# Level totals and decayed keys of a chunked linear recurrence: VectorE in place of GpSimd

**Profile.** The page is one execution under the profiler, slowest core; times in us unless marked ns, Lnnn a source line. Parts: engine busy times, 40 slices in busy tenths (PEclk is TensorE's granted clock), DMA queues, the critical chain, the costliest instruction groups (busy, mean ns, idle before and its releaser), DMA issues.

```text
span 1546.3 us, 30601 instructions
## 1 busy us (share of the span) xinstructions
PE 1506.5 (97%) x12010; PEld 1426.3 (92%) x12010; DVE 1129.9 (73%) x2135; ACT 829.7 (54%) x1593; POOL 126.0 (8%) x159
## 2 busy tenths in 40 slices
PE   8999999999999999999999999999999999999997
PEld 7998778998999999999999987899889999999996
DVE  7893778765576786887779757878555868769865
ACT  7446655575454535545764565446645545354653
POOL 1230123000100000000003100330000000000000
PEclk9999999999999999999999999999999999999998
DMA  6645654453444132235543467345435521303562
GB/s 222 201 148 172 250 197 128 151 178 97 138 150 136 42 100 92 80 126 184 184 141 126 159 230 256 115 144 164 157 96 163 150 82 58 134 29 110 177 215 80
DMA packets 76331, 222.78 MB, mean 144 GB/s; under 512 B 7923, under 2 KB 25715, under 8 KB 76060
## 3 DMA queue, kind: packets, MB, share of 16 engines
q1 hardware_dynamic: 76188, 220.81, 43.8%
HBM read 208.97 MB, written 14.44 MB: 144 GB/s over the span
## 4 chain that ended last, share of the span: by engine, by line
PE 74%; DVE 15%; issue 4%; ACT 3%; DMA 3%; SPq 1%; DVEq 0%; ACTq 0%
PE ps L1260 51%; PE ps L1315 8%; PE ps L1257 5%; DVE w_rest L1642 3%; PE ps L1519 1%; PE ps L1506 1%; PE ps L1534 1%; DVE sc L2002 1%; DMA kc<-kcT 1%; DMA w_raw<-w 1%; DVE w_rest L1676 1%; ACT w_high L865 1%; PE ps L1362 1%; DVE h_rest L1848 1%; DVE norm_every L1798 1%
## 5 line engine op out<-in xcount | busy, mean ns | idle before, releaser
L1260 PE MATMUL ps<-h_high,w_rest 128*128 128x320 f32 (+1 forms) x1888 | 567.8, 301 | 2.9 <-DVE w_rest L1642 1.2
L1260 PE MATMUL ps<-h_high,w_high 128*128 128x320 f32 (+1 forms) x1888 | 558.2, 296 | 0.0
L1260 PE MATMUL ps<-h_rest,w_high 128*128 128x320 f32 (+1 forms) x1888 | 558.2, 296 | 0.0
L1642 DVE TENSOR_TENSOR w_rest<-w_raw,w_high 128x1024 fp32r<-128x1024 f32 x300 | 372.6, 1252 | 31.8 <-ACT w_high L865 30.6
L865 ACT ACTIVATE w_high<-w_raw 128x1024 fp32r<-128x1024 f32 x303 | 316.1, 1051 | 111.9 <-PE ps L1260 74.6
L1260 PEld LDWEIGHTS ps<-h_high,w_rest 128*128 128x128 f32 x1888 | 358.0, 190 | 18.6 <-issue 10.9
L1260 PEld LDWEIGHTS ps<-h_rest,w_high 128*128 128x128 f32 x1888 | 358.3, 190 | 0.5
L1260 PEld LDWEIGHTS ps<-h_high,w_high 128*128 128x128 f32 x1888 | 358.2, 190 | 0.0
L1260 PE MATMUL ps<-u_high,w_rest 128*128 128x320 f32 (+1 forms) x512 | 153.4, 300 | 0.0
L1260 PE MATMUL ps<-u_high,w_high 128*128 128x320 f32 (+1 forms) x512 | 151.6, 296 | 0.0
L1260 PE MATMUL ps<-u_rest,w_high 128*128 128x320 f32 (+1 forms) x512 | 151.5, 296 | 0.0
(11 more groups left out here) (269 smaller groups left out, 2568.2 us busy)
## 6 DMA issues: line engine op xcount, KB each, us to landing
w_raw<-w SPq DMA_DIRECT2D x336, 512.0 KB, 3.6
kc<-kcT SPq DMA_DIRECT2D x16, 512.0 KB, 8.4
vc<-vc SPq DMA_DIRECT2D x16, 512.0 KB, 6.9
s_in<-s SPq DMA_DIRECT2D x8, 512.0 KB, 6.6
ss<-s_in SPq DMA_DIRECT2D x8, 512.0 KB, 6.2
bias<-rel_scratch SPq DMA_DIRECT2D x8, 512.0 KB, 5.3
rel_scratch<-rel_row SPq DMA_DIRECT2D x1, 2560.0 KB, 12.8
bias<-rel_scratch SPq DMA_DIRECT2D x8, 256.0 KB, 5.2
```

The source lines that it names most:

```text
L1260: last = pe.matmul(ps[:, bank, 0:n], wt[:, slot, c, :], xt[:, c, :], **flags)
L1642: V.tensor_tensor(wlo[:, v % RING], raw[:, v % RING], whi[:, v % RING].bitcast(F32), ALU.subtract).then_inc(S["w_lo_d"], 1)
```

**Timings so far.**

| what | value |
|---|---|
| time, median of 3 | 1548.93 us |
| the profiled execution: its time, its span | 1548.08 us, 1546.3 us |
| TensorE (PE) busy | 1506.5 us, 97% |
| VectorE (DVE) busy | 1129.9 us, 73% |
| ScalarE (ACT) busy | 829.7 us, 54% |
| GpSimd (POOL) busy | 126.0 us, 8%, 159 instructions |
| granted clock of TensorE | 0.996 |
| L1642, 300 weight rests on VectorE | 372.6 us, mean 1252 ns |

**Computes.**

```python
def step(state, inp):                       # one chunk of the recurrence
    qc, kc, vc, gc = inp                    # gc = log of the forget gate f
    b = jnp.cumsum(gc, axis=2)
    diff = b[:, :, :, None, :] - b[:, :, None, :, :]
    decay = jnp.exp(jnp.where(causal[:, :, None], diff, NEG_INF))
    scores = jnp.einsum('bhtsk,bhsk->bhts', qc[:, :, :, None, :] * decay, kc)
    out = (jnp.einsum('bhts,bhsv->bhtv', scores, vc)
           + jnp.einsum('bhtk,bhkv->bhtv', qc * jnp.exp(b), state))
    b_last = b[:, :, -1:, :]
    state = (jnp.exp(b_last[:, :, 0, :, None]) * state
             + jnp.einsum('bhsk,bhsv->bhkv', kc * jnp.exp(b_last - b), vc))
    return state, out
```

**Change tried.** The step `lev` of GpSimd is gone. Its totals and its keys are made by VectorE, inside VectorE's own step `lev`: the totals ahead of its wait for TensorE's scores, the keys behind the last mask copy. Operations, shapes and semaphores are the same.

```diff
--- before.py
+++ after.py
@@ -792,27 +792,6 @@
                 V.tensor_tensor(wlo[:, v % RING], raw[:, v % RING], whi[:, v % RING].bitcast(F32),
                                 ALU.subtract).then_inc(S["w_lo_p"], 1)
 
-            def lev(l, h, G, g):
-
-                k = 2 * l + h
-                for lv in ((1, 2), (3, 4), (5, 6), (7,))[G]:
-                    if lv == 1:
-                        if h and g == 0:
-                            pool.wait_ge(S["s_out0"], 32 * l + 32)
-                        pool.wait_ge(S["f_set"], 4 * k + 2 * g + 2)
-                    else:
-                        pool.wait_ge(S[f"t_up{g}"], 7 * k + lv - 1)
-                    _, n, _, f = level_of(h, lv, g)
-                    V.tensor_tensor(tot(h, lv)[:, heads[g], 0:n], f[:, :, :, 0], f[:, :, :, 1], ALU.mult).then_inc(S[f"t_up{g}"], 1)
-                pool.wait_ge(S[f"lv{g}"], 4 * k + G + 1)
-                for lv in range(max(1, 2 * G), 2 * G + 2):
-                    if lv > 1:
-                        pool.wait_ge(S[f"k_up{g}"], 7 * k + lv - 1)
-                    s, n, cols, f = level_of(h, lv, g)
-                    keys = kb[h][:, heads[g], cols].rearrange("p a (n two s) -> p a n two s", two=2, s=s)[:, :, :, 0, :]
-                    V.tensor_tensor(keys, keys, f[:, :, :, 1].unsqueeze(3).broadcast_to([P, 2, n, s]), ALU.mult)\
-                        .then_inc(S[f"k_up{g}"], 1)
-
             def wide(l, i):
 
                 if i == 0:
@@ -852,7 +831,7 @@
 
             for v in range(2, RING):
                 rest(v)
-            table = {"lev": lev, "wide": wide, "s_upd": s_upd, "kc_own": kc_own, "r_spr": r_spr, "a_spr": a_spr}
+            table = {"wide": wide, "s_upd": s_upd, "kc_own": kc_own, "r_spr": r_spr, "a_spr": a_spr}
             for o in outs:
                 steps(o, table)
 
@@ -2022,6 +2001,29 @@
                     V.tensor_tensor(q, q, f[:, :, :, 0].unsqueeze(3).broadcast_to([P, 2, n, s]), ALU.mult)\
                         .then_inc(S[f"q_up{g}"], 1)
 
+                def totals():
+                    for lv in ((1, 2), (3, 4), (5, 6), (7,))[G]:
+                        if lv == 1:
+                            if h and g == 0:
+                                dve.wait_ge(S["s_out0"], 32 * l + 32)
+                            dve.wait_ge(S["f_set"], 4 * k + 2 * g + 2)
+                        else:
+                            dve.wait_ge(S[f"t_up{g}"], 7 * k + lv - 1)
+                        _, n, _, f = level_of(h, lv, g)
+                        V.tensor_tensor(tot(h, lv)[:, heads[g], 0:n], f[:, :, :, 0], f[:, :, :, 1], ALU.mult)\
+                            .then_inc(S[f"t_up{g}"], 1)
+
+                def keys_up():
+                    for lv in range(max(1, 2 * G), 2 * G + 2):
+                        if lv > 1:
+                            dve.wait_ge(S[f"k_up{g}"], 7 * k + lv - 1)
+                        s, n, cols, f = level_of(h, lv, g)
+                        dve.wait_ge(S[f"t_up{g}"], 7 * k + lv - 1)
+                        keys = kb[h][:, heads[g], cols].rearrange("p a (n two s) -> p a n two s", two=2, s=s)[:, :, :, 0, :]
+                        V.tensor_tensor(keys, keys, f[:, :, :, 1].unsqueeze(3).broadcast_to([P, 2, n, s]), ALU.mult)\
+                            .then_inc(S[f"k_up{g}"], 1)
+
+                totals()
                 dve.wait_ge(S[f"lv{g}"], 4 * k + G + 1)
                 dve.wait_ge(S[f"qx_a{g}"], 7 * k + 2 * G + 1)
                 if G == 0:
@@ -2043,6 +2045,7 @@
                     own.wait()
                     fill(2, 0, 1).then_inc(S[f"sc_set{g}"], 1)
                     rise(1)
+                    keys_up()
                     return
                 s = 1 << (2 * G - 1)
                 dve.wait_ge(S[f"sc_set{g}"], 4 * k + G)
```

**Outcome.** The kernel now needs 0.54% more time.

The kernel with the change took 1558.76 us (median of 4 runs, 1558.27 to 1560.7) against 1549.53 us for the kernel before in the same comparison (1548.35 to 1551.18). The ratio is 1.0054, with a 95% interval from 1.0043 to 1.0066: slower by about 8.3 us (the two medians themselves differ by 9.2 us). The likeliest case forecast was 1551.5 us. The measured median lies 0.26 us above the upper end of the range, 1558.5 us; the ratio put on the 1548.93 us that the forecast started from gives 1557.3 us, inside it.

What follows compares the result with a forecast made beforehand. The prediction took TensorE to bound the kernel, with VectorE close behind. To 1548.9 us it added 2.6 us for losses in the two stretches of h = 0 and nothing elsewhere: 1551.5 us, range 1547.5 to 1558.5 us.

Steps and rivals of the forecast that it cites:

- VectorE's added work: In four stretches of level steps: about 10 us more for VectorE in each, 40 us in all.
- What comes back when GpSimd no longer makes keys and totals: In each stretch, VectorE's weight rests and other work run freer without GpSimd beside them, giving back 1 to 2 us.
- 1 to 1.5 us in each of the two stretches of h = 0: There VectorE ends up full, weight rests arrive later, the ring of four blocks hides most; this loss reaches TensorE.
- At nothing in the others, since VectorE idles more there: In the stretches at 200 and 980 us the added load fits VectorE's idle time, so TensorE loses nothing.
- The sum and its range: Whole kernel: 1548.9 + 2.6 = 1551.5 us, range 1547.5 to 1558.5 us; chances faster 0.12, same 0.45, slower 0.43.
- the strongest slower way: Stretches of h = 0: only half the slack is usable, weight-rest waits cost 4 to 5 us in each; 1558 us.

**Why the prediction's pieces were right or wrong.**

**The main cause.** VectorE is the engine that TensorE waits on in the level steps, in unbroken stretches of its queue, and the change adds work inside them. In the longest one, between a reciprocal and the scaling that ScalarE and then TensorE wait for, the work grew from 8.45 to 9.24 us and TensorE's wait from 1.76 to 2.56 us; over the kernel before, the change and five variants of it the two moved together within 0.02 us. The same wait stands in both layers, and two others for query products grew by 0.9 and 1.0 us (1.01 to 1.92 us, 0.73 to 1.69 us). The total loss was 8.3 us, ratio 1.0054 (1.0043 to 1.0066); these waits account for some 3.5 us of it, and the rest was not followed wait by wait.

**VectorE's added work, forecast at 40 us.** Right: the new operations sum to 40.1 us, 24.4 for keys and 15.7 for totals.

**What comes back when GpSimd no longer makes keys and totals, forecast at 1 to 2 us a stretch.** Too small: VectorE was busy only 17.6 us longer in all, so 22.5 us came back, 5 to 6 us a stretch. The mean of weight rests was the wrong row to judge by, as most of them run with GpSimd idle. Two other groups of VectorE over the span, before:

```profile
L1848 DVE TENSOR_TENSOR h_rest<-reg,h_high 128x256 fp32r<-128x256 f32 x32 | 16.4, 554 | 0.0
...
L1981 DVE TENSOR_TENSOR q_mov<-reg,f_tot 128x256 f32<-128x256 f32 x20 | 11.5, 575 | 2.4 <-DVE reg L1977 0.5
```

and after:

```profile
L1827 DVE TENSOR_TENSOR h_rest<-reg,h_high 128x256 fp32r<-128x256 f32 x32 | 12.1, 418 | 0.0
...
L1960 DVE TENSOR_TENSOR q_mov<-reg,f_tot 128x256 f32<-128x256 f32 x20 | 8.5, 425 | 2.1
```

Products that read two tensors of the on-chip memory took 575 ns with GpSimd's keys beside them and 425 ns without, rests 554 and 418 ns. It is the keys that do this: with the totals alone left on GpSimd they took 425 and 419 ns, with the keys alone left there 548 and 524 ns. The Trainium skill's page "SBUF — State Buffer" (section "Terms") says that VectorE and GpSimd share one pair of ports, which one instruction holds alone until it ends. These means agree with that, without proving how the sharing works.

**The relief belongs to the keys.** With the keys alone moved, VectorE did 24.4 us more and was busy 6.8 us longer, and the kernel took 1552.55 us, ratio 1.0012. With the totals alone moved it took 1562.96 us, ratio 1.0078, more than for the whole change: the keys left on GpSimd slow the totals (898 ns on average for the first of a 320-column half, 484 ns in the change), and these stand ahead of the mask copies; that this is the whole reason was not tested. So once the keys are moved, it is the totals that cost: going from keys alone to the whole change is 0.42%, some 6.5 us, for 15.7 us of operations, and VectorE gets 10.8 us busier by them. In the profile of the keys alone, the stretches of h = 0 took 0.8 and 1.0 us less than in the kernel before, and those of h = 1 took 3.2 and 2.6 us more.

**"1 to 1.5 us in each of the two stretches of h = 0", through weight rests that arrive later.** These are the level steps of the first half of the tokens (320 columns), once in each layer; h = 1 is the second half. The forecast was right in size, 1.3 and 1.0 us in one profiled execution of each kernel, and only in part by the way that was forecast. The waits for weight rests in these stretches did grow, from 0.19 to 0.81 us in the first and from nothing to 0.34 us in the third. But the larger growth in the first was the wait at 62 us, for a query product behind totals and keys (1.92 us for 1.01 us), and the waits for mask copies shrank (0.69 us gone, 0.34 us for 0.87). That the sum comes out in the forecast size is partly luck.

**"At nothing in the others, since VectorE idles more there".** This is the step that failed: the load in the stretches at 200 and 980 us was said to fit into VectorE's idle time, at no cost. The stretches of h = 1 lost 2.9 and 4.9 us, three quarters of the 10.6 us between the two profiled executions. VectorE is idle for 19.2 of 90 us in the second stretch, but of this 2.58 us lie in front of the unbroken run of work, where it waits for a head norm from ScalarE, and none inside it, where TensorE waits for VectorE. An average of idle time over 90 us said nothing of the run that ends the wait. Of the 4.9 us, 0.75 us belong to a point where TensorE waited for a transfer of `kc` for 1.26 us instead of 0.51; no run here tells whether the change caused that.

**The sum and its range, 1551.5 us and 1547.5 to 1558.5 us; the strongest slower way, 1558 us through weight rests.** The sum was short by 6 to 7 us, nearly all of it from the step that failed, and the median lies 0.26 us above the range. The slower way was right in its time, by luck: it asked for 4 to 5 us of waits for weight rests in each stretch of h = 0, and these waits grew by 0.6 and 0.3 us there, 1.0 us in all (0.19 us in the level stages before, 1.15 us after).

**The clock.** It was not in the prediction. In the profiles most of the loss stands as slower matmuls: TensorE is busy 9.2 us longer and idle only 1.4 us longer. The granted clock fell from 2.4 to 1.2 GHz at three level steps with waits of 1.9 to 2.6 us, and once more at 972 us, together 8.6 us of full-clock time. That is not the size of the loss by the clock. With extra matmuls that kept TensorE busy at these steps the clock stayed at 1.00, and the kernel still took 1556.82 us, ratio 1.0040 (1.0025 to 1.0055); the stretches of h = 1 lost 2.1 and 3.5 us where the change lost 2.9 and 4.9 us. And with the keys alone moved, falls took some 7 us of full-clock time and the kernel was only 1.7 us slower. By the medians 2.2 us came back with the clock, net of what the extra matmuls cost, and the intervals overlap. One place shows where the rest goes: TensorE, no longer slowed, next waited 0.81 us for VectorE's mask copies at 256 us, where the change had no such wait.

**Order against load.** With keys and totals both one output later, the same work on VectorE, the kernel took 1555.28 us, ratio 1.0035 (1.0025 to 1.0045). By the medians two thirds of the loss stay and one third goes with the place, though the intervals just touch. The part that stays is put down to VectorE's load as a whole; it was followed to its end only at the one wait between the reciprocal and the scaling, where the moved work had stayed inside the same unbroken stretch (wait 2.27 us, 2.56 us in the change), and the others of it stay open.

**What to carry to other kernels.**

Before giving an engine more work, look at the waits of the engine that bounds the kernel and follow each back to where the engine waited for last sat idle: work put inside that unbroken run lengthens the wait by as much, and the mean idle share of a stage does not show it. Two elementwise engines that slow each other can make a move nearly free (the keys, 24.4 us of work for 1.7 us of time), so test each kind of operation alone. A fall of the clock seen in a profile need not be a loss of its size: ask which engine would have been waited for without it, and keep the waiting engine busy in one run to find out.

**What the runs showed of the hardware.**

- VectorE's two-input operations ran 33 and 35% longer on average where GpSimd made the key products (554 for 418 ns, 575 for 425 ns); the first totals of a half with 320 columns 1.9 times (898 for 484 ns, means of four).
- The granted clock did not follow the length of a single wait: it fell after 1.92 us at 62 us in the change and after 1.99 us near 246 us with the keys one output later, and held after 2.34 us at 62 us with the totals alone on VectorE.
- Totals of 4 to 16 elements take VectorE 156 to 170 ns, where a 256-element product takes 423: small operations are dear for their size.
- The work that GpSimd keeps still slows single operations of VectorE. In the change the longest total took 1450 ns, with a rest of `att_sq` on GpSimd beside it, and the eight totals of 32 elements took 504 ns on average; 192 ns with the totals moved behind mask copies and keys, where query products of 256 elements went from 420 to 475 ns instead.

```profile
252.66 1.70 DVE L2013 TENSOR_TENSOR f_tot<-f_tot 128x64 f32<-128x64 f32 x2
252.72 1.58 POOL L829 TENSOR_TENSOR h_rest<-att_sq,h_high 128x640 fp32r<-128x640 f32 x1 [2.85 <-ACT h_high L1116]
```
